# Row reciprocals, the recurrence's products on VectorE, and one affine step on ScalarE

**Trace summary.** How to read it: one execution, slowest core, us unless ns; L and a number is a source line. 1 busy time by engine, 2 the same in 40 slices (tenths; PEclk the granted TensorE clock), 3 DMA queues, 4 the chain that set the end, 5 groups by cost and what they waited for, 6 DMA issues and landing times.

```text
span 2029.5 us, 34143 instructions
## 1 busy us (share of the span) xinstructions
PE 1951.0 (96%) x11697; PEld 1857.0 (92%) x11697; DVE 1582.7 (78%) x2251; ACT 1087.2 (54%) x2063; POOL 423.4 (21%) x370
## 2 busy tenths in 40 slices
PE   6889999999998899999999899999999999999997
PEld 6788888888886799999999899999999899999997
DVE  6869789688798878798888877687778877677776
ACT  6565665765564555555556555444445544444443
POOL 2439557477493001000000101000000100000000
PEclk9999999999998999999999999999999999999999
DMA  6787796876864798678868876567758855555553
GB/s 188 219 235 218 218 282 198 256 239 209 262 203 150 248 294 256 221 226 260 262 221 263 276 224 204 178 191 234 224 181 257 268 175 175 174 178 175 174 176 122
DMA packets 368592, 442.17 MB, mean 218 GB/s; under 512 B 24641, under 2 KB 298593, under 8 KB 368449
## 3 DMA queue, kind: packets, MB, share of 16 engines
q1 hardware_dynamic: 366560, 434.64, 69.3%
q0 software_dynamic: 1888, 5.67, 0.8%
HBM read 346.00 MB, written 94.32 MB: 217 GB/s over the span
## 4 chain that ended last, share of the span: by engine, by line
PE 80%; DVE 10%; ACT 3%; issue 2%; POOL 2%; DMA 2%; SPq 1%; DVEq 0%; ACTq 0%; POOLq 0%
PE results L2163 21%; PE scores_a L2163 15%; PE tail L2163 15%; PE results L1932 12%; PE aux L2163 9%; PE scores_a L1932 4%; DVE hn_lo L1577 1%; DVE w_lo L1429 1%; PE aux L2048 1%; DMA hacc<-h_scratch 1%; DVE xc L1655 1%; PE tail L1983 1%; ACT prob L1103 1%; PE tail L1972 1%; DVE w_lo L1587 1%
## 5 line engine op out<-in xcount | busy, mean ns | idle before, releaser
L1092 ACT ACTIVATE w_hi<-w_raw 128x512 fp32r<-128x512 f32 (+1 forms) x424 | 299.6, 729 | 336.8 <-PE results L2163 160.8
L1587 DVE TENSOR_TENSOR w_lo<-w_raw,w_hi 128x512 fp32r<-128x512 f32 (+1 forms) x424 | 341.7, 824 | 24.9 <-ACT w_hi L1092 24.6
L2163 PE MATMUL results<-hn_hi,w_hi 128*128 128x348 f32 x576 | 187.6, 326 | 6.2 <-ACT held L1336 1.9
L1009 ACT ACTIVATE w_hi<-raw 128x1024 fp32r<-128x1024 f32 x110 | 116.0, 1059 | 133.2 <-PE results L1932 101.3
L2163 PE MATMUL results<-hn_lo,w_hi 128*128 128x348 f32 x576 | 185.7, 322 | 0.0
L2163 PE MATMUL results<-hn_hi,w_lo 128*128 128x348 f32 x576 | 185.6, 322 | 0.0
L1429 DVE TENSOR_TENSOR w_lo<-raw,w_hi 128x1024 fp32r<-128x1024 f32 x110 | 154.2, 1406 | 35.9 <-ACT w_hi L1009 35.8
L2163 PE MATMUL scores_a<-hn_hi,w_hi 128*128 128x348 f32 x480 | 157.2, 328 | 0.1
L2163 PE MATMUL scores_a<-hn_hi,w_lo 128*128 128x348 f32 x480 | 155.9, 325 | 0.0
L2163 PE MATMUL scores_a<-hn_lo,w_hi 128*128 128x348 f32 x480 | 155.7, 324 | 0.0
L985 POOL DMA_DIRECT2D out<-hid_raw x8 | 4.4, 553 | 613.2 <-DVE hid_raw L1762 613.0
(11 more groups left out here) (301 smaller groups left out, 5866.5 us busy)
## 6 DMA issues: line engine op xcount, KB each, us to landing
w_raw<-s_raw SPq DMA_DIRECT2D x120, 512.0 KB, 4.0
w_raw<-in_w_up SPq DMA_DIRECT2D x144, 256.0 KB, 4.0
w_raw<-in_w_down SPq DMA_DIRECT2D x144, 256.0 KB, 3.5
w_lo<-s_scratch SPq DMA_DIRECT2D x72, 512.0 KB, 4.3
w_hi<-s_scratch SPq DMA_DIRECT2D x144, 256.0 KB, 3.5
raw<-in_w_in SPq DMA_DIRECT2D x70, 512.0 KB, 5.1
s_raw<-xrow SPq DMA_DIRECT2D x46, 512.0 KB, 5.7
s_scratch<-w_lo SPq DMA_DIRECT2D x36, 512.0 KB, 5.3
```

The source lines that it names most:

```text
L1009: nc.scalar.activation(like_unit1(w_hi[w_slot(n % U1)], n % U1), raw_unit1(n % U1), ACT.Copy).then_inc(w_hi_done, 1)
L1092: nc.scalar.activation(ring(w2_hi, u, ks[0], len(ks)), raw_slots(u, ks[0], len(ks)), ACT.Copy)\
L1587: nc.vector.tensor_tensor(w2_lo[u.s][:, PHYS[ks[0]]:PHYS[ks[0]] + len(ks), :], raw_slots(u, ks[0], len(ks)), ring(w2_hi.bitcast(F32), u, k ...
L2163: last = nc.tensor.matmul(out, w, x, start=start and part == 0, stop=stop and part == 2, skip_group_check=True)
```

**Old kernel.**

- median of 3 runs: 2032.01 us (2028.29 to 2033.16)
- profiled execution: 2031.35 us, span 2029.5 us
- TensorE busy, whole span: 1951.0 us (96%)
- VectorE / ScalarE / GpSimd busy: 1582.7 / 1087.2 / 423.4 us
- first 700 us: TensorE busy: 647.35 us
- first 700 us: VectorE / ScalarE / GpSimd busy: 563.70 / 417.53 / 386.72 us
- 190 to 310 us (looped block): TensorE, VectorE busy: 117.53, 95.01 us
- 555 to 700 us (last block): TensorE, VectorE busy: 128.12, 126.22 us

**Reference program.**

```python
r = sigmoid(einsum(xh, wa) + ba);  i = sigmoid(einsum(xh, wx) + bx)
log_a = -8.0 * r * softplus(-lam)
a = exp(log_a)
bt = sqrt(-expm1(2.0 * log_a)) * (i * xc)      # two products with i
h_t = a_t * h_{t-1} + bt_t                     # associative scan
lru_out = gelu(gt) * h
h = x + concat([attn_out, lru_out]) @ w_out
hn = h * rsqrt(mean(h * h) + EPS) * g          # rmsnorm before the MLP
```

**Change tried.** The affine step 0.5 a + 0.5 moves from VectorE to ScalarE, between exponential and tanh. Both products with ix move from GpSimd to VectorE. The reciprocal of the second norm's first part is taken on 116 rows x 6 columns, and TensorE spreads the result over the partitions through diagonal matrices. The 16 scalings of the MLP's first input are divided otherwise over the attention rounds. The sinks are set by ScalarE. The last three low parts of the next block's input are made before the last output half is taken, and of the next block's first transposes the second half moves behind the last round's.

```diff
 # GpSimd
                 for h in range(2):
                     pool.wait_ge(sig_done, blk.before(8) + 4 * h + 4)
-                    nc.gpsimd.tensor_tensor(pair(ix, n, h), pair(ix, n, h), pair(xc, n, h), ALU.mult).then_inc(ix_done, 1)
                     make_sums(blk, f"ix{h}")
-                for h in range(2):
-                    pool.wait_ge(ix_done, blk.before(2) + h + 1)
-                    pool.wait_ge(drive, blk.before(2) + h + 1)
-                    nc.gpsimd.tensor_tensor(pair(ix, n, h), pair(ix, n, h), pair(rt, n, h), ALU.mult).then_inc(scan_in, 1)
 # ScalarE
+            def rows_deviation2():
+                act.wait_ge(rows2, 1)
+                nc.scalar.activation(row2(0), aux[0:YR, 0, 0:YT], ACT.Sqrt, scale=1.0 / D, bias=eps_t[0:YR, 0:1]).then_inc(row2_std, 1)
+            def rows_diagonal2():
+                act.wait_ge(row2_inv, 1)
+                for r in range(YT):
+                    nc.scalar.activation(diag2(r), ident[0:YR, 0:YR], ACT.Copy, scale=row2(1)[:, r:r + 1]).then_inc(diag2_done, 1)
+            def inverse_rows2():
+                act.wait_ge(sum2_all, 1)
+                nc.scalar.activation(sums[:, :, :], tail[:, :, 0:NH], ACT.Copy).then_inc(std2_done, 1)
...
+                        if blk.first and h == 0:
+                            act.wait_ge(freed, 2)
+                        nc.scalar.activation(pair(av, n, h), pair(av, n, h), ACT.Identity, scale=0.5, bias=half_t[:, 0:1])
                         for j in (2 * h, 2 * h + 1):
                             nc.scalar.activation(tiles(rt, n)[:, j, :], tiles(rt, n)[:, j, :], ACT.Tanh,
...
                     if u == 9 and blk.last:
-                        deviation2(0)
+                        rows_deviation2()
+                    if u == 11 and blk.last:
+                        rows_diagonal2()
...
+                if blk.last:
+                    inverse_rows2()
                 exps(blk, 0)
 # VectorE
-                        link(nc.vector.tensor_scalar(q0, q0, 0.5, 0.5, ALU.mult, ALU.add))
+                        nc.vector.tensor_tensor(pair(ix, n, h), pair(ix, n, h), m, ALU.mult).then_inc(ix_done, 1)
...
                         link(nc.vector.tensor_scalar(pair(av, n, h), pair(av, n, h), -2.0, -1.0, ALU.mult, ALU.add))
+                        nc.vector.tensor_tensor(pair(ix, n, h), pair(ix, n, h), pair(rt, n, h), ALU.mult).then_inc(scan_in, 1)
...
-                    if blk.last and u >= 12:
-                        inverse(0, u - 12)
-                    if u == 12:
+                    if blk.last and u == 10:
+                        dve.wait_ge(row2_std, 1)
+                        nc.vector.reciprocal(row2(1), row2(0)).then_inc(row2_inv, 1)
...
+                    if u == 13:
                         link(nc.vector.tensor_copy(carry[:, :].rearrange("p (j o) -> p j o", o=1), tiles(xc, n)[:, :, end - 1:end]))
...
+                    if blk.last and r >= 2:
+                        normalise0(range((0, 2, 3, 6, 7)[r - 2], (2, 3, 6, 7, 10)[r - 2]))
...
-                    if blk.last and r >= 3:
-                        normalise0((0, 3, 2, 1)[r - 3])
...
+                if blk.last:
+                    normalise0(range(10, 16))
                 for couple in range(4):
                     take_out(blk, 8 + 2 * couple)
+                    if nxt and couple == 3:
+                        low_x(nxt, range(5, KT))
                     take_out(blk, 9 + 2 * couple)
...
-                    if nxt and couple >= 1:
+                    if nxt and 1 <= couple < 3:
                         low_x(nxt, range(max(0, 3 * couple - 4), 3 * couple - 1))
 # TensorE
+            def rows_sum2():
+                for r in range(YT):
+                    last = nc.tensor.matmul(aux[0:YR, 0, r:r + 1], sums_flat()[:, r * YR:(r + 1) * YR], ones[:, 0:1],
+                                            start=True, stop=True)
+                last.then_inc(rows2, 1)
+            def rows_spread2():
+                pe.wait_ge(diag2_done, YT)
+                for r in range(YT):
+                    h, c = divmod(r, YT // 2)
+                    last = nc.tensor.matmul(tail[:, h, c * YR:(c + 1) * YR], ones[0:YR, :], diag2(r), start=True, stop=True)
+                last.then_inc(sum2_all, 1)
...
+                            if cs[0] == 0 and u == 13 and blk.last:
+                                rows_spread2()
...
-                        sum_all2(0)
+                        rows_sum2()
...
-                        transpose_x(nxt, 0)
+                        transpose_x(nxt, 0, (0,))
                     transpose_p(blk, r)
+                    if nxt and not blk.first and r == len(blk.rounds) - 1:
+                        transpose_x(nxt, 0, (1,))
```

More of the change, by code:

```diff
@@ L88 @@
 K_SAMPLE = CHUNK + FIRST
-CHAIN1 = 40
+CHAIN1 = 38
 V_GMIX, V_GFFN, V_CW, V_CB, V_BA, V_BX, V_LAM, V_SC, V_SL = 0, 8, 16, 32, 36, 40, 44, 48, 60
@@ L264, in build_program @@
         eps_t = sb("eps_t", [P, 1])
+        half_t = sb("half_t", [P, 1])
         phase1 = ExitStack()
@@ L414, in build_program @@
         scores_ready, bound_done, exp_done = sem("scores_ready"), sem("bound_done"), sem("exp_done")
-        share_done = sem("share_done")
+        share_done, sink_set = sem("share_done"), sem("sink_set")
         probs_done, pT_ready, pT_copied = sem("probs_done"), sem("pT_ready"), sem("pT_copied")
@@ L425, in build_program @@
         sum2_all, std2_done = sem("sum2_all"), sem("std2_done")
+        rows2, row2_std, row2_inv, diag2_done = sem("rows2"), sem("row2_std"), sem("row2_inv"), sem("diag2_done")
         norm0, hq_sq, hq_sum = sem("norm0"), sem("hq_sq"), sem("hq_sum")
@@ L559, in sq_tile, with row2, diag2 @@
             return sq[:, :, :].rearrange("p r n -> p (r n)")[:, 0:TB]
+        def row2(j):
+            return tiny[0:YR, 2 * j:2 * j + 2, :].rearrange("p a b -> p (a b)")[:, 0:YT]
+        def diag2(r):
+            return sq[:, :, :].rearrange("p r n -> p (r n)")[0:YR, r * YR:(r + 1) * YR]
         def sums_flat():
@@ L1123, in deviation1, with set_sinks @@
                 nc.scalar.activation(rstd[:, 0:blk.n], aux[:, 0, 0:blk.n], ACT.Copy).then_inc(std_done, 1)
+            def set_sinks():
+                act.wait_ge(const_in, 5 * 16)
+                s8 = sink8[:, :].rearrange("p (a h) -> p a h", h=2)
+                for dst, rows in ((sink, HEAD), (sink_s, SAMPLE)):
+                    for hh in range(2):
+                        m = slice(hh * rows, (hh + 1) * rows)
+                        for t, sign in enumerate((1.0, -1.0)):
+                            last = nc.scalar.activation(dst[m, t, :], s8[m, :, hh], ACT.Copy, scale=sign)
+                last.then_inc(sink_set, 1)
             def mix_block(blk):
@@ L1140, in mix_block @@
                           .then_inc(cache_copied, 1)
+                        set_sinks()
                     if u < LT:
@@ L1502, in bound @@
                 sk, minus = (sink_s[m, t, :] if qn == SAMPLE else sink[m, t, :] for t in range(2))
+                if blk.first and r == 0:
+                    dve.wait_ge(sink_set, 1)
                 dve.wait_ge(scores_ready, blk.before(7, 5) + r + 1)
@@ L1536, in inverse, with normalise0 @@
                 link(nc.vector.reciprocal(sums[:, h, at], sums[:, h, at]))
[L1538 to L1543, removed]
+            def normalise0(at):
+                dve.wait_ge(std2_done, 1)
+                for i in at:
+                    k, c = (0, 3, 2, 1)[i // 4], i % 4
+                    x, h = hn_slot(k), int(k >= 2)
+                    g = V_GFFN + 4 * (k in (1, 2))
+                    dve.wait_ge(hn_in[k], 16)
                     nc.vector.scalar_tensor_tensor(x[:, c, :], x[:, c, :], vec[:, g + c:g + c + 1], sums[:, h, :],
@@ L1588, in weights_low @@
                                             ring(w2_hi.bitcast(F32), u, ks[0], len(ks)), ALU.subtract).then_inc(wlo_done, len(ks))
[L1590 to L1599, removed]
             def mix_block(blk):
@@ L1611, in mix_block @@
                         next_split(blk, u)
-                    if u == 12 and blk.first:
-                        set_sinks()
                     if u < LT:
@@ L1661, in mix_block @@
                         nc.vector.tensor_tensor(pair(rt, n, h), pair(gT, n, h), pair(xc, n, h), ALU.mult).then_inc(mixed, 1)
-                    if blk.last and u >= 12:
-                        inverse(0, u - 12)
-                    if u == 12:
+                    if blk.last and u == 10:
+                        dve.wait_ge(row2_std, 1)
+                        nc.vector.reciprocal(row2(1), row2(0)).then_inc(row2_inv, 1)
+                    for h in [h for h in range(2) if blk.lows[h] == u]:
+                        dve.wait_ge(lru_hi, blk.before(2) + h + 1)
+                        nc.vector.tensor_tensor(mix_lo[:, 4 + 2 * h:6 + 2 * h, 0:n], tiles(rt, n)[:, 2 * h:2 * h + 2, :],
```

(13 more changed lines are left out.)

**Estimate beforehand.** TensorE was taken as the limit in the stage before the MLP, with only its waits to win. The sum was 2032 - 5 - 3 - 2 + 1, about 2023 us, range 2014 to 2033.

**Effect.** Change in run time: -0.87%.

The median of 4 runs is 2013.92 us (2011.15 to 2015.59), beside 2031.91 us for the kernel before; the ratio is 0.9913, 95% interval 0.9896 to 0.993. The kernel became 18 us faster. That lies at the lower edge of the forecast range (2014 to 2033 us), and the gain is twice the 9 us that were forecast.

A forecast was written before the change was run, and what follows sets the result against it.

The forecast's parts named there:

- The forecast of 5 us: At block boundaries before the MLP: making the last three tiles' low parts before the weight splits wins about 5 us.
- the list of waits: TensorE's largest waits before the MLP: 10.8 us for qT, 10.8 us for xg_lo, including 5.6 us at the start.
- 3 us forecast: Last block: 4.6 us of reciprocals and 2.1 us of idling go, 3.5 us of work comes, about 3 us less.
- a cost of 1.4 us net: Last block: VectorE's 3.5 us of added work set against the 2.1 us it idled for GpSimd's product.
- 0 to 1 us lost in each: Three looped blocks: 3.5 us added meets 1.59 us slack; shorter VectorE instructions limit the 1.9 us cost to 0-1 each.
- The other side of the forecast: All five blocks: VectorE's added 3.5 us delays TensorE undiminished, 17.5 us against 10 gained, near 2039 us; slower given 0.09.
- 2 us forecast: Last block's attention: spreading the scales over the attention rounds should give 2 us more.

**Why the prediction was right in direction and too small.**

**The main cause.** The order at three block boundaries and the move of two products off GpSimd in the last block make most of the gain, and the first is kept whole only with the second. Between the last query columns of a looped block and the first unit of the next, 8.1 us came off (195.22 to 187.12 us over three boundaries). With the three low parts put back behind the two weight splits the kernel took 2021.4 us instead of 2013.9. The other way round, with that order alone put into the kernel before, it took 2026.2 us against 2030.4: it reached the last block 9.3 us earlier, but in the last block VectorE waited 7.2 us for GpSimd's products, 5.2 us of it behind the squares of the second norm in GpSimd's queue, and 4.9 us were lost again. With the products back on GpSimd the kernel after took 2022.4 us, and with them on VectorE in the last block alone 2012.3 us, all that there is to win from them. Put in one after the other, by the ratios, the order gives 4.9 us, everything else but the products 4.3 and the products 8.5, each uncertain by 2 to 5 us. By the traces, 8 us more came than the 9 that were forecast: 3.1 at the boundaries, 2.8 before the second block, 0.9 that the looped blocks did not lose, 0.7 in the last block and up to the MLP, and 0.6 in the MLP.

**The boundaries: right mechanism, too small.** With the low parts of the next block's last three input tiles made before the last output half and not behind the two weight splits, TensorE's waits for them are gone. The forecast of 5 us came from the list of waits, 10.8 us for xg_lo less the 5.6 us at the start. The list counted 1.7 us of waiting at each boundary; the stretch between the same two events shrank by 2.5 to 2.8 us at each. TensorE's idle time in the stretches before, length less busy time, was 2.5 to 2.7 us each and would have given up to 7.6 us. The order alone gives 7.1 of the 8.1 us; what gave the other 1 us was not tried by itself.

**The last block: 3 us forecast, 2.6 us measured, by other terms and by luck.** The forecast took 4.6 us for the reciprocals and 2.1 us for the wait off and put 3.5 us of added work on. The failed step is that a saving on VectorE was counted in full because VectorE was behind there. It was behind because it waited for GpSimd and ran beside it. With the products moved, VectorE idles 1.92 us for TensorE ahead of the last query columns, and with the wide reciprocals put back the units took 74.55 us instead of 74.43. The time did not show it (2013.7 against 2013.9 us), though the trace lost 2.0 us behind the units. The products, forecast as a cost of 1.4 us net (3.5 less 2.1), were the gain: with them back on GpSimd the last block's units took 83.05 instead of 74.43 us. The 2.1 us that VectorE waited in the trace before were no measure of it. There GpSimd had the first product ready half a microsecond before VectorE came to it. When the order alone let the block begin 9.3 us earlier, the squares ahead of that product, which wait for data that come back from memory, ended only 3.2 us earlier, and a new wait of 5.2 us opened. Between the kernel with the products on GpSimd again and the kernel after, 10.6 us of waiting for GpSimd go, four products of 6.8 us (2.58 + 1.63 + 1.51 + 1.09) come, and VectorE's other instructions are shorter by 65.25 + 6.8 - 68.64 = 3.4 us; that is 7.2 of the 8.6 us. VectorE's wait for TensorE ahead of the last query columns is also shorter by 2.6 us (1.92 instead of 4.47), and small waits for ScalarE are longer. That wait is the change's own: TensorE spreads the short reciprocals ahead of those columns, and it waited 3.71 us for them because VectorE, held up by GpSimd, came late to the short reciprocal. So 8.6 us is the price of products on GpSimd together with the short reciprocals, not alone.

**The looped blocks: right, and for a plainer reason.** The forecast let 3.5 us of added work meet 1.59 us of slack and hoped for shorter instructions to make up for it: 0 to 1 us lost in each. Measured: 69.95 us for a looped block's units before, 69.96 to 70.04 after. TensorE is busy through all of it in both traces, so what VectorE does within its slack does not show. The hoped-for shortening did come: in the third block VectorE's busy time fell from 62.71 to 59.01 us although its work grew, while GpSimd's fell from 58.88 to 47.30 us; in the other two looped blocks VectorE's fell by 3.1 and 2.5 us. The other side of the forecast, VectorE's added work landing on TensorE in every block, did not happen.

**GpSimd beside VectorE.** Eight spare products on GpSimd that nobody waits for took the kernel to 2019.0 us and made VectorE's 59 instructions in the last block's units 5.3 us longer. Over the first 700 us the weight splits, which read two operands from SBUF, took 1406 ns in the mean before and 1299 after, and the additions of the output halves, which read one operand from PSUM, 588 and 587 ns (busy us, mean ns; two rows before, two after):

```profile
L1429 DVE TENSOR_TENSOR w_lo<-raw,w_hi 128x1024 fp32r<-128x1024 f32 x110 | 154.2, 1406 | 35.9 <-ACT w_hi L1009 35.8
...
L1531 DVE TENSOR_TENSOR hacc<-results,hacc 128x448 f32<-128x448 f32 (+1 forms) x40 | 23.3, 588 | 27.2 <-PE results L1932 26.7
...
L1467 DVE TENSOR_TENSOR w_lo<-raw,w_hi 128x1024 fp32r<-128x1024 f32 x110 | 142.5, 1299 | 44.8 <-ACT w_hi L1012 44.7
...
L1571 DVE TENSOR_TENSOR hacc<-results,hacc 128x448 f32<-128x448 f32 (+1 forms) x40 | 23.3, 587 | 21.9 <-PE results L1968 21.9
```

With nothing changed but the products back on GpSimd the splits took 1401 ns, with the products on GpSimd in the first four blocks 1410 ns, and the additions 586 ns in both. The Trainium skill, "SBUF — State Buffer", section "Who interferes with whom", says that a VectorE instruction with two SBUF inputs contends with a GpSimd instruction that reads SBUF, and one with a single SBUF input does not outside the two-port modes; these two groups agree with it. The lengthening costs time in the last block alone: with the products on GpSimd in the first four blocks the kernel took 2012.3 us.

**From the last block to the MLP: 2 us forecast, 3.1 us measured.** The forecast gave all of it to the scales spread over the rounds. With the wide reciprocals back, 2.0 of the 3.1 us were lost in the trace, so some 1.1 us are left for the scales. Part of the 2.0 us is TensorE's clock: before, TensorE waited 3.59 and 2.22 us one shortly after the other, its granted clock was 0.51 from 620 to 630 us, nearly all of it at 1.2 GHz, and 13 matmuls started 0.37 us apart instead of 0.20, which is 2.2 us. With the wide reciprocals back, TensorE waited 1.41 and 2.74 us there and 13 matmuls were again 0.37 us apart. After, the clock stayed at 1.00 from 605 to 625 us. The scales were not taken back by themselves.

**What stays open.** 2.8 us lie before the second block, and the forecast had nothing for them. The run with the order alone had 2.0 us of these although its first block differs from the kernel before in nothing but the boundary; its trace was 1.3 us ahead at the first unit already. In the five other traces of kernels with most of the change in them, the second block's first unit is taken between 134.72 and 136.57 us. Part of the 2.8 us is therefore not shown to be the change's, and no run took the rest apart. The forecast's list also held two waits for query columns in the first block, 5.8 of its 10.8 us, to which it gave no price. They are gone after, but TensorE waits there for other things instead (2.2 us for low parts of weights, 1.9 us for vT). How the 8.5 us of the products divide between the wait for GpSimd's queue and GpSimd's work beside VectorE is not shown either; the 5.3 us of the spare products are an upper bound for the second. The affine step's move, the sinks and the split transposes were not tried by themselves.

**What to carry to other kernels.**

Read what a reordering can be worth from the limiting engine's idle time (length less busy time) in a stretch between two events that both kernels have, not from the list of waits: here 7.6 us against 5.2, with 8.1 won. Where an instruction that somebody waits for stands in a queue behind other work, look at when that work can end: if it does not move with a gain further up, a wait opens, and the gain is kept only if the queue is cleared too. Before counting a saving on a busy engine, ask whether it is behind by its own work or by what it waits for and runs beside.

**What the runs showed that was not expected.**

Taking work off GpSimd and giving it to VectorE left VectorE less busy: in the third block's units 59.01 instead of 62.71 us, with four products more and two affine steps fewer. With only the products put back on GpSimd in the first four blocks, VectorE was as busy in the looped blocks' units as with them (59.11 to 59.62 us against 58.23 to 59.62). And GpSimd work that nothing waits for is not free: 13.3 us of it in the last block made the units there 5.1 us longer.
